# Seven more weight slots around the end of the feed-forward part of a two-block transformer kernel

**Profiler page.** One profiled execution on the slowest core, in us unless ns is written; L12 is line 12 of the kernel. 1 busy time (PEld: TensorE's weight loads), 2 busy tenths in 40 slices (PEclk: granted clock), 3 DMA queues, 4 the chain that ended last, 5 costly groups with the idle time before them and its releaser, 6 DMA issues.

```text
span 715.1 us, 11675 instructions; the slowest of 8 cores (708.1 to 715.1 us)
## 1 busy us (share of the span) xinstructions
PE 560.0 (78%) x4815; PEld 488.9 (68%) x4815; DVE 423.1 (59%) x684; ACT 311.7 (44%) x554; POOL 77.9 (11%) x91
## 2 busy tenths in 40 slices
PE   3489988889889989999999999989998655003324
PEld 2489968789888979999999899978675111001111
DVE  2777676674774778999978644485322015355532
ACT  3046586442446437666666533363432010055522
POOL 0010000000000000000000200010000003775740
PEclk9559999999999998999999999999999665556556
DMA  8984335696300899977756565536999997999994
GB/s 267 349 296 147 124 107 181 200 300 213 93 28 1 258 323 335 328 236 260 227 164 181 159 204 179 185 112 196 335 340 319 336 332 243 316 332 332 332 312 166
DMA packets 46294, 167.16 MB, mean 234 GB/s; under 512 B 5432, under 2 KB 5744, under 8 KB 46112
## 3 DMA queue, kind: packets, MB, share of 16 engines
q1 hardware_dynamic: 36000, 130.57, 56.3%
q0 software_dynamic: 10240, 35.83, 15.4%
HBM read 166.24 MB, written 0.14 MB: 233 GB/s over the span
## 4 chain that ended last, share of the span: by engine, by line
PE 55%; DMA 17%; DVE 12%; issue 6%; ACT 4%; POOL 3%; SPq 1%; DVEq 1%; another core or an unknown queue 0%; POOLq 0%; ACTq 0%
PE ps L399 12%; PE ps L401 12%; PE ps L400 12%; DMA more<-in_w_pq 5%; DMA raw<-in_w_ada 4%; DMA wrows<-in_v,idx 3%; DMA raw<-in_w_mobw 3%; PE ps L926 2%; DVE wlo L394 2%; DVE acc L1568 2%; POOL more L551 2%; SPq L503 1%; PE ps L1113 1%; PE ps L559 1%; PE ps L786 1%
## 5 line engine op out<-in xcount | busy, mean ns | idle before, releaser
L399 PE MATMUL ps<-hhi,whi 128*128 128x256 f32 x672 | 199.5, 297 | 7.7 <-DVE hlo L1542 6.1
L400 PE MATMUL ps<-hlo,whi 128*128 128x256 f32 x672 | 193.4, 288 | 0.0
L401 PE MATMUL ps<-hhi,wlo 128*128 128x256 f32 x672 | 193.2, 288 | 0.0
L399 PEld LDWEIGHTS ps<-hhi,whi 128*128 128x128 f32 x672 | 132.0, 196 | 12.6 <-issue 9.2
L400 PEld LDWEIGHTS ps<-hlo,whi 128*128 128x128 f32 x672 | 132.4, 197 | 0.6 <-issue 0.5
L401 PEld LDWEIGHTS ps<-hhi,wlo 128*128 128x128 f32 x672 | 132.2, 197 | 0.0
L394 DVE TENSOR_TENSOR wlo<-raw,whi 128x1024 fp32r<-128x1024 f32 x56 | 68.2, 1221 | 30.5 <-ACT whi L388 30.4
L388 ACT ACTIVATE whi<-raw 128x1024 fp32r<-128x1024 f32 x56 | 59.0, 1055 | 41.6 <-DMA raw<-in_w_win 25.7
L394 DVE TENSOR_TENSOR wlo<-more,whi 128x1024 fp32r<-128x1024 f32 x47 | 57.2, 1221 | 28.0 <-ACT whi L388 28.0
L388 ACT ACTIVATE whi<-more 128x1024 fp32r<-128x1024 f32 x47 | 49.5, 1053 | 30.2 <-PE ps L401 30.2
L399 PE MATMUL ps<-ahi,whi 128*128 128x256 f32 x176 | 49.9, 284 | 1.4 <-DVE alo L1888 1.4
(11 more groups left out here) (438 smaller groups left out, 974.3 us busy)
## 6 DMA issues: line engine op xcount, KB each, us to landing
raw<-in_w_ada SPq DMA_DIRECT2D x31, 512.0 KB, 10.9
more<-in_w_up SPq DMA_DIRECT2D x24, 512.0 KB, 14.5
raw<-in_w_win SPq DMA_DIRECT2D x22, 512.0 KB, 10.4
raw<-in_w_up SPq DMA_DIRECT2D x19, 512.0 KB, 10.6
more<-in_w_down SPq DMA_DIRECT2D x14, 512.0 KB, 4.1
more<-in_w_ada SPq DMA_DIRECT2D x9, 512.0 KB, 11.2
more<-in_w_pq SPq DMA_DIRECT2D x9, 512.0 KB, 19.5
spare<-in_w_ada SPq DMA_DIRECT2D x8, 512.0 KB, 8.4
```

Source lines behind the costliest of these rows:

```text
L399: pe.matmul(o, wh, bh, start=start, stop=False, skip_group_check=True)
L400: pe.matmul(o, wh, bl, start=False, stop=False, skip_group_check=True)
L401: return pe.matmul(o, wl, bh, start=False, stop=stop, skip_group_check=True)
```

**Timings so far.**

| | us |
|---|---|
| median of 3 runs | 720.8 (719.63 to 722.45) |
| profiled execution, own time | 716.89 |
| span of its slowest core (core 0) | 715.1 |
| spans of the 8 cores | 708.1 to 715.1 |
| mean granted TensorE clock | 0.864 to 0.879 |
| busy on core 0: TensorE / VectorE / ScalarE / GpSimd | 560.0 / 423.1 / 311.7 / 77.9 |
| read from device memory | 166.24 MB, 233 GB/s over the span |

**Reference program.**

```python
# end of the first block
x = x + gate2 * ((jax.nn.silu(a) * b) @ ffn_w_down)      # (256 x 2816) @ (2816 x 1024)

# second block
h = rmsnorm_2(x, mix_norm_g[l])
proj = h @ w_in[l]
rq, rk, rv, rg, mq, mk, mv, ga, gb = jnp.split(proj, offsets, axis=-1)
...
y_a = (from_heads(ret) * jax.nn.silu(rg)) @ ret_w_branch[l]
...
y_b = from_heads(att) @ moba_w_branch[l]
merged = jax.nn.sigmoid(ga) * y_a + jax.nn.sigmoid(gb) * y_b
x = x + merged @ w_out[l]
h2 = rmsnorm_2(x, ffn_norm_g[l])
x = x + peer(h2, peer_w_q[l], peer_sub_keys[l], peer_u[l], peer_v[l])

# peer: 8 heads, the best 16 of 128 x 128 experts for each, rows of 1024 gathered from two tables
q = (ht @ w_q).reshape(T, PEER_HEADS, 2, half)
s = jnp.einsum('thcd,hcnd->thcn', q, sub_keys).astype(jnp.float32)
...
experts = jnp.take_along_axis(cand_i, pos, axis=-1)
...
u = u_tab[ec]
a = jax.nn.gelu(jnp.einsum('td,thkd->thk', hc, u), approximate=False)
return jnp.einsum('thk,thkd->td', gc * a, v_tab[ec])
```

**Modification.** Seven slots are added: one more in `more` (the 4 KB of each partition that the zero block held), one over a free accumulator of the first block (`acc3s`), three over activations that the down projection has read (`acts`), and two over the norm's temporary (`tmps`). Each but the first opens at a load with a fixed number (`OPENED`), and that load waits for what frees the memory. The accumulator slot and the two temporary slots are used again until the query projection; the three over activations hold one tile each. The six late slots open five loads later than before (`rkmk` + 43 for + 38). Arrays of the second block are moved so that they lie off the slots or are written only after the tile there has been used, and the product `rp` is kept elsewhere than in `tmp`. The four banks of the down projection are opened by the start flag of its first products, so the zero block, its memset, its copy and the four matmuls go.

```diff
-MORE = 12
+MORE = 13
...
-LATE = 2 * SPLIT
-FIRST_LATE = T["rkmk"][0] + 38
+OPENED = {"acc": T["up"][31] + 22, "act": T["down"][5] + 23, "tmp": T["rkmk"][0] + 27, "halves": T["rkmk"][0] + 43}
+EXTRA = [(OPENED["acc"], "acc", 0)] + [(OPENED["act"] + 5 * _i, "act", _i) for _i in range(3)]
+EXTRA += [(OPENED["tmp"] + _i, "tmp", _i) for _i in range(2)] + [(OPENED["halves"] + _i, "halves", _i) for _i in range(2 * SPLIT)]
+FIRST_EXTRA = RING + MORE
 SLOT, USE, BEFORE = [], [], []
 _last = {}
+
+def reused(s, g):
+
+    if s < FIRST_EXTRA:
+        return True
+    return EXTRA[s - FIRST_EXTRA][1] in ("acc", "tmp") and g < T["pq"][0]
+
 for _g in range(TOTAL):
+    _opens = [FIRST_EXTRA + _i for _i, _e in enumerate(EXTRA) if _e[0] == _g]
     if _g < FIRST_MORE:
         _s = _g % RING
     elif _g < FIRST_MORE + MORE:
         _s = RING + _g - FIRST_MORE
-    elif FIRST_LATE <= _g < FIRST_LATE + LATE:
-        _s = RING + MORE + _g - FIRST_LATE
+    elif _opens:
+        _s = _opens[0]
     else:
-        _s = min((_t for _t in _last if _t < RING + MORE), key=_last.get)
+        _s = min((_t for _t in _last if reused(_t, _g)), key=_last.get)
...
-        zz = big("zz", [P, 512], f32r, offset=o_ + 7168)
-        zf = big("zf", [P, 512], offset=o_ + 9216)
-        MORE0 = o_ + 11264
+        MORE0 = o_ + 7168
...
+        acts_at = up_at[0]
+        assert acts_at == R1 + 24 * 1024
+        acts = big("acts", [P, 3, TILE], offset=acts_at)
...
+        rp = big("rp", [P, 4, SEQ], offset=up_at[0] - 4096)
...
+        acc3s = big("acc3s", [P, 1, TILE], offset=R1 - 4 * TILE)
+        tmps = big("tmps", [P, 2, TILE], offset=G0)
...
             if b is not None:
                 eng.wait_ge(used[KINDS[b]], nth(b))
-            elif SLOT[n] >= RING + MORE:
-                eng.wait_ge(tile_used, len(SPLITS))
+            elif SLOT[n] >= FIRST_EXTRA:
+                _, kind, i = EXTRA[SLOT[n] - FIRST_EXTRA]
+                if kind == "acc":
+                    eng.wait_ge(S("mod_summed"), 8)
+                elif kind == "act":
+                    eng.wait_ge(tile_used, nth(T["down"][4 * i + 5]))
+                elif kind == "tmp":
+                    eng.wait_ge(*after("tokens_turned", 1))
+                    eng.wait_ge(*after("hown_made", 1))
+                    eng.wait_ge(S("h_lo"), 3 * KC)
+                else:
+                    eng.wait_ge(tile_used, len(SPLITS))
...
-                    pool.wait_ge(raw_used, nth(FIRST_LATE + LATE - 1))
+                    pool.wait_ge(raw_used, nth(LAST_HALVES))
...
-            pe.wait_ge(S("zeros_made"), 1)
-            for b in range(4):
-                pe.matmul(ps[:, b, :], zz[:, 0:P], zz[:, :], start=True, stop=False, skip_group_check=True)
             pe.wait_ge(S("act_lo"), FC)
...
-                                    ahi[:, j], alo[:, j], False, False)
+                                    ahi[:, j], alo[:, j], j == 0 and c % 2 == 0, False)
...
-            act.wait_ge(S("zf_made"), 1)
-            act.activation(zz[:, :], zf[:, :], ACT.Copy).then_inc(S("zeros_made"), 1)
...
-            dve.memset(zf[:, :], 0.0).then_inc(S("zf_made"), 1)
...
-            rp = tmp[:, 0:4, :]
```

More of the change, by code:

```diff
@@ L97 @@
     _last[_s] = _g
+assert len({_e[0] for _e in EXTRA}) == len(EXTRA)
+LAST_HALVES = max(_g for _g in range(TOTAL) if SLOT[_g] >= FIRST_EXTRA and EXTRA[SLOT[_g] - FIRST_EXTRA][1] == "halves")
 def nth(g):
@@ L257, in build_program @@
         msq = big("msq", [P, 4, SEQ])
+        bias = big("bias", [P, HPG, SEQ])
+        mask = big("mask", [P, SEQ])
+        hown = big("hown", [P, KC, OWN])
+        acts_at = up_at[0]
+        assert acts_at == R1 + 24 * 1024
+        acts = big("acts", [P, 3, TILE], offset=acts_at)
         pr = big("pr", [P, HPG, SEQ])
         ptm = big("ptm", [P, HPG * TT, P])
+        spm = big("spm", [P, HPG, SEQ])
+        rp = big("rp", [P, 4, SEQ], offset=up_at[0] - 4096)
+        qT = big("qT", [P, 2, P])
+        ro = big("ro", [P, HPG, RV])
+        x2 = big("x2", [P, QW])
+        h2 = big("h2", [P, QW])
+        h2T = big("h2T", [P, HPG, P])
+        attT = big("attT", [P, P])
+        assert up_at[0] <= acts_at + 12 * 1024
+        up_at[0] = acts_at + 12 * 1024
         rot = big("rot", [P, 4 * P + 2 * SEQ])
@@ L263, in build_program @@
         dec = big("dec", [P, HPG, SEQ])
-        mask = big("mask", [P, SEQ])
-        bias = big("bias", [P, HPG, SEQ])
-        hown = big("hown", [P, KC, OWN])
         xown = big("xown", [P, KC, OWN])
@@ L271, in build_program @@
         qsw = big("qsw", [P, P])
-        qT = big("qT", [P, 2, P])
-        spm = big("spm", [P, HPG, SEQ])
         st = big("st", [P, 32])
-        ro = big("ro", [P, HPG, RV])
         junk = big("junk", [P, QW])
-        x2 = big("x2", [P, QW])
-        h2 = big("h2", [P, QW])
-        h2T = big("h2T", [P, HPG, P])
         assert up_at[0] <= MORE0, (up_at[0], MORE0)
@@ L319, in build_program @@
         att = big("att", [P, HPG, MD])
-        attT = big("attT", [P, P])
-        assert up_at[0] <= R1
+        assert up_at[0] <= R1 - 4 * TILE
+        acc3s = big("acc3s", [P, 1, TILE], offset=R1 - 4 * TILE)
+        tmps = big("tmps", [P, 2, TILE], offset=G0)
         ps = ctx.enter_context(nc.psum_tensor("ps", [P, 8, 512], f32))
@@ L326, in bank @@
             return ps[:, b:b + n, :].rearrange("p b c -> p (b c)")
-        w_loaded = [S(f"w_loaded{s}") for s in range(RING + MORE + LATE)]
+        w_loaded = [S(f"w_loaded{s}") for s in range(FIRST_EXTRA + len(EXTRA))]
         rows_loaded = [S(f"rows_loaded{s}") for s in range(ROWS)]
@@ L337, in tile @@
                 return spare[:, :]
-            if s >= RING + MORE:
-                return wrows[:, s - RING - MORE, :]
+            if s >= FIRST_EXTRA:
+                _, kind, i = EXTRA[s - FIRST_EXTRA]
+                return {"acc": acc3s, "act": acts, "tmp": tmps, "halves": wrows}[kind][:, i, :]
             return raw[:, s, :] if s < RING else more[:, s - RING, :]
@@ L1938, in _ @@
             dve.wait_ge(*after("rot_made", 1))
-            rp = tmp[:, 0:4, :]
             dve.tensor_tensor(keys2[:, 0:4, :], keys2[:, 0:4, :], over(rot[:, P:P + SEQ], 4), mul)
-            link(dve.tensor_tensor(rp, ps[:, 2:4, :].rearrange("p b (c t) -> p (b c) t", c=2), over(rot[:, P + SEQ:P + 2 * SEQ], 4), mul))
-            dve.tensor_tensor(flat(keys2[:, 0:4, :]), flat(keys2[:, 0:4, :]), flat(rp), add).then_inc(step("rotated"), 1)
+            link(dve.tensor_tensor(rp[:, :, :], ps[:, 2:4, :].rearrange("p b (c t) -> p (b c) t", c=2), over(rot[:, P + SEQ:P + 2 * SEQ], 4), mul))
+            dve.tensor_tensor(flat(keys2[:, 0:4, :]), flat(keys2[:, 0:4, :]), flat(rp[:, :, :]), add).then_inc(step("rotated"), 1)
             dve.wait_ge(*after("m_root", 1))
```

**Effect.** New time over old: 0.993, so faster.

The changed kernel takes 716.8 us (median of 20 runs, 713.1 to 762.4) beside 722.4 us for the kernel before in as many runs; the ratio is 0.993 with a 95% interval of 0.9905 to 0.9956, that is 5.0 us less (3.2 to 6.9). The forecast was 711.0 us, 707.5 to 716.5. The kernel before itself came out 1.6 us above the 720.8 us of its first three runs.

A forecast was written before the change was run, and what follows sets the result against it. The prediction took weight transfers to bound the kernel from about 495 us. Its sum was 720.8 - 10 = about 711 us, with nothing from the zero matmuls; it forecast 711.0 us, between 707.5 and 716.5.

The forecast's parts named there:

- What bounds the time: From about 495 us weight transfers on full DMA engines, 335 to 338 GB/s; before that the queue waits for its 20 slots.
- Seven tiles, 10.9 us, of which 10 stay: Saturated weight stream: seven 0.5 MB tiles fetched early, 1.55 us each, end it 10.9 us earlier at most; 10 us taken.
- TensorE can follow, as its waits for transfers are longer than the gain: From 536 to 605 us TensorE's own waits name transfers for 12.4 us, more than the gain, so it can follow.
- The zero matmuls give nothing: Before the down projection: four zero matmuls, memset and copy lie beside the wait for the last activation tile; no effect.
- The tail shifts as a whole: Behind the projections, top-16 and gathers of 64 expert rows hang on the last query tile and shift as a whole.
- A slot stops the queue, and the loads behind it arrive no earlier: Rival: a new slot queued before its tile is free stops the queue; time stays about 720.5 us; held for unlikely.

**Why the prediction missed: right stream, lost clock.**

The change gave 5.0 us (ratio 0.993, 0.9905 to 0.9956) where 10 were forecast. The main cause of the gain are the seven slots: they bring about 8 us behind the down projection. The miss of 5.8 us has three parts. The main one in the mechanism: giving up the zero matmuls halves TensorE's clock at the start of the down projection, which lengthens it by 2.3 us, and this step was said to cost nothing. The slots bring 8 us, not 10. And the forecast started from a time of the kernel before that was 1.6 us low.

- **What bounds the time: right.** It was said that from about 495 us the weight stream sets the end, and that before it the queue stands for want of slots. With the new slots the transfers from 440 to 460 us, in the down projection, rose from 185 to 268 GB/s, and in five of six traces with the seven slots the last weight lands 123.5 to 124.0 us behind the last down product, for 133.0 to 133.4 in the kernel before. The Trainium skill, "DMA: Bandwidth & Descriptors", section Bandwidth, gives about 358 GB/s for a core when both of a memory domain stream. The traces stay below it: 335 to 338 GB/s in the saturated windows before, and 349 in the fullest slice of either page. One reading was too wide: the chain of waits before ran through transfers of a branch and of the query projection; the output projection's stood only among TensorE's waits.
- **Seven tiles, 10.9 us, of which 10 stay: mis-sized by about 2 us.** The lead is seven tiles indeed, 3.6 MB, 30 us behind the last down product. At 50 us it is 3.2 MB, at 120 us 2.9. The last weight thus comes 9.4 us earlier, and the first gather, which waits on a chain of query products, sub-key scores and top-16 rather than on the last weight, 8.4 us. From the last down product to the end the four differences on one and the same chip are 3.6, 8.1, 9.0 and 9.2 us; the first is the profiled execution of the changed kernel itself, the others are repeats or have filler matmuls. The best value is from a chip on which the seven slots stood with filler matmuls in the place of the zero matmuls: there the cores that kept a granted clock of 0.86 or more took 8.1 us less than in the kernel before (7.4 to 8.8). Part of the loss was found: without the three slots over activations, which hold one tile each, the last weight lands 3.0 us later, not 3 x 1.55 = 4.7. What the later opening of the six late slots costs was not tested.
- **TensorE can follow, as its waits for transfers are longer than the gain: it followed, but not by its waits alone.** Its waits for transfers from 536 to 605 us fell from 12.8 to 7.4 us on the slowest core of each trace, by less than the gain. From the last down product to the first sub-key product it was idle 16.3 to 17.1 us in the changed kernel on three chips, for 19.2 and 19.7 before, and busy 95.6 to 95.7 for 100.1 and 100.4. In that stretch the granted clock stood at half for 9 to 19 us by core, for 22 to 32 before, so TensorE was faster there as well as less idle.
- **The zero matmuls give nothing: wrong, and this is the step that failed.** They lay beside a wait, so their 1.13 us of busy time was indeed free. But they kept TensorE's clock up. From the last up product to the first down product 3.40 us pass in both kernels; idle time in it rose from 1.42 to 2.55 us, the granted clock fell from 1.00 to 0.50 (1.2 GHz) for up to 6.8 us, and the down projection took 65.7 us for 63.4. Given up alone, with no slot added, the zero block brought the half clock on 7 of 8 cores. Four filler matmuls in its place took it away: on one chip it came on 7 of 8 cores without them and on 0 of 8 with them. The filler took 1.8 us (1.0 to 2.6) off the span of the cores there that kept a granted clock of 0.86 or more, so the loss stands in the time as well. The Trainium skill, "TensorE: Matmul & The Clock Gate", Part 1, says that the throttled state is the default and that activity releases it. The traces agree: the granted clock was at 0.50 behind the idle 2.55 us and back at 1.00 once the products of the down projection ran, 3.4 or 6.8 us after it had fallen.
- **The tail shifts as a whole: right within the scatter.** From the first gather to the end it is 112.5 us before and 111.5 to 114.8 us in six traces with the slots; the 114.8 are those of the changed kernel's own profile, in which only 3.6 us of the gain are left at the end.
- **A slot stops the queue, and the loads behind it arrive no earlier: the queue did stop, and it cost little.** At the three slots over activations it waited 17.7 us in all, and the load behind each was issued 3.7 us after its own slot had come free. At the first temporary slot it stood 15.7 us, to 488.4 us, when the norm was done; there the next of the old slots came free only 1.1 us later, so nothing was held up. The lead of seven tiles at 30 us shows that the loads had caught up by then.
- **The sum as it came out.** 722.4 - 8.1 + 1.8 = 716.1 us, and 716.8 were measured. Of the 5.8 us between that and the forecast, 1.6 are the base (720.8 from three runs, 722.4 from twenty), about 2 the clock and about 2 the slots.

What stays open: the two values of 8.1 and 1.8 us are from one chip, and of the cores' spans rather than of the slowest core's time. The ratio with the filler was 0.9874 (0.9847 to 0.9900) on one chip, without it 0.993 and 0.992 on two others, and the zero block given up alone was at 1.0019 (0.9992 to 1.0046); these agree with 2 us for the clock, but do not show it alone.

**What to carry to other kernels.**

Work that is free by the chain of waits may still keep TensorE's clock up: before taking matmuls out of a gap, read the granted clock and the idle time there, and put a few throw-away matmuls back if it falls. When a weight stream alternates between waiting for slots and saturating the engines, a slot was worth one tile's transfer time at most here (1.55 us), and about 1.0 us for those filled only once. A slot that opens late stops the queue while it waits, so the total wait of the queue (76.4 and 76.7 us) does not tell whether slots help; the bytes landed do. Leaving out bytes is no stand-in for a slot: a tile that isn't transferred still holds its place in the queue.

**What the runs showed of the hardware.**

An idle stretch of 2.55 us in front of the down projection brought the half clock on 30 of 32 cores (the changed kernel on three chips, the zero block given up alone on a fourth). One of 1.42 us, with four more matmuls ahead of it, brought it on none of 8 in the kernel before and none of 16 with filler matmuls on two other traces; on two chips with stretches at 0.81 before, it came on 1, 3, 1 and 4 cores of 8 even with the gap filled. It lasted 3.4 or 6.8 us and, on three chips, made the down projection 1.3 to 1.5 or 2.5 to 2.7 us longer. At half clock a product of 256 columns came every 0.21 us for 0.12. Those stretches of 0.81, 3 to 130 us long, were in every trace of two chips, on two cores of one trace of a third, and in neither trace of the fourth, for nearly the same code.
